# Two kinds of start in a 2,600-us transformer kernel: the second group of each feed-forward moved ahead of the first turning, and plain norms turned behind 12 products

## The diff under test

In a feed-forward's first round the first unit of group 1 goes into banks 2 and 3 before group 0 is turned, the turning uses bank 4, and the gate rows (feed-forwards 4 to 8) use banks 5 and 6, both at once. ScalarE and VectorE take the split of the ring's next unit ahead of silu and of the multiplication of group 0. Group 1 is read from banks 2 and 3, all later groups from 0 and 1. For plain norms, block 1 is turned after the first block's products with the first unit of the next phase, as it was already done for the other norms; its unit is split ahead of the norm's block.

```diff
--- before.py
+++ after.py
@@ -940,6 +940,8 @@
                     bank = ph.get("banks", (0, 2))[g % 2]
                     if g == 1:
                         settle(summed, "mods_added")
+                        if ph.get("gate"):
+                            take("gate_read", 2)
 
                     def part(u, ks, blocks):
                         wait_lo(pe, u)
@@ -1005,18 +1007,18 @@
                 u0, f = ph["u0"], ph["f"]
                 n0 = f * GROUPS
 
-                def gu(u, k0, lead, blocks=range(NB)):
+                def gu(u, k0, lead, blocks=range(NB), bank=0):
 
                     wait_lo(pe, u, lead)
                     for c in range(4):
                         for b in blocks:
-                            i = three(ps[:, b, :], HThi[:, k0 + c, b * P:(b + 1) * P], HTlo[:, k0 + c, b * P:(b + 1) * P],
+                            i = three(ps[:, bank + b, :], HThi[:, k0 + c, b * P:(b + 1) * P], HTlo[:, k0 + c, b * P:(b + 1) * P],
                                       whi[:, u % RING, c * 512:(c + 1) * 512], wlo[:, u % RING, c * 512:(c + 1) * 512],
                                       k0 + c == 0, k0 + c == DC - 1)
                     if NB - 1 in blocks:
                         i.then_inc(s_used, 1)
 
-                def turn_act(lead, ahead=False):
+                def turn_act(lead, ahead=False, bank=2):
 
                     pe.wait_ge(sem("ffn_act"), lead + (n0 + 1))
                     if not ahead:
@@ -1026,7 +1028,7 @@
                             pe.wait_ge(sem("ffn_act_lo"), lead)
                     for c in range(2):
                         for b in range(NB):
-                            i = nc.tensor.transpose(ps[:, 2, c * SEQ + b * P:c * SEQ + (b + 1) * P], av[:, b, c * P:(c + 1) * P], ident)
+                            i = nc.tensor.transpose(ps[:, bank, c * SEQ + b * P:c * SEQ + (b + 1) * P], av[:, b, c * P:(c + 1) * P], ident)
                     i.then_inc(sem("ffn_turned"), 1)
 
                 def down(u, b, c, own, first=False, last=False):
@@ -1042,17 +1044,21 @@
                     wait_lo(pe, u, lead)
                     pe.wait_ge(sem("ffn_act_lo"), g + 1)
 
-                def step(lead, first):
-
-                    pe.wait_ge(sem("ffn_act"), lead + (n0 + 1))
-                    gu(u0 + 2, 0, lead)
-                    gu(u0 + 3, 4, lead)
+                def down_step(lead, first):
+
                     down_ready(u0 + 4, lead, lead + n0)
                     for c in range(2):
                         for b in range(NB):
                             i = down(u0 + 4, b, c, 0, first and c == 0)
                     i.then_inc(s_used, 1)
                     turn_act(lead + 1)
+
+                def step(lead):
+
+                    pe.wait_ge(sem("ffn_act"), lead + (n0 + 1))
+                    gu(u0 + 2, 0, lead)
+                    gu(u0 + 3, 4, lead)
+                    down_step(lead, False)
 
                 for b in range(NB):
                     take("h_ready")
@@ -1061,16 +1067,18 @@
                         norm_turn(nb, 1)
                     take("h_ready")
                     gu(u0 + 1, 4, 0, [b])
-                turn_act(0)
+                settle(summed, "mods_added")
+                gu(u0 + 2, 0, 0, bank=2)
+                turn_act(0, bank=4)
                 if ph["gate"]:
-                    settle(summed, "mods_added")
-                    gate_rows(ph, 0, 3)
-                step(0, True)
+                    for half in range(2):
+                        gate_rows(ph, half, 5 + half)
+                gu(u0 + 3, 4, 0, bank=2)
                 if ph["gate"]:
-                    take("gate_read")
-                    gate_rows(ph, 1, 3)
+                    take("gate_read", 2)
+                down_step(0, True)
                 with pe.Fori(1, GROUPS - 2) as i:
-                    step(i, False)
+                    step(i)
 
                 L, d9, d10 = GROUPS - 2, u0 + 3 * GROUPS - 2, u0 + 3 * GROUPS - 1
                 pe.wait_ge(sem("ffn_act"), L + n0 + 1)
@@ -1089,8 +1097,6 @@
                     norm_turn(nx, 0)
                 down(d10, 1, 0, 1)
                 down(d10, 1, 1, 1, last=True).then_inc(s_used, 1)
-                if ph["gate"]:
-                    take("gate_read")
                 if ph["mods"]:
                     pe.wait_ge(s_made, made_by[f])
 
@@ -1108,11 +1114,11 @@
                 if n == 1:
                     take("vectors_copied")
 
-                nb = phases[n - 1] if n and phases[n - 1]["kind"] == "norm" and phases[n - 1]["shift"] is not None else None
+                nb = phases[n - 1] if n and phases[n - 1]["kind"] == "norm" else None
                 if kind == "norm":
                     plain = ph["shift"] is None
-                    for b in range(1 if follows(n - 1) and plain else 0, NB if plain else 1):
-                        norm_turn(ph, b)
+                    if not (follows(n - 1) and plain):
+                        norm_turn(ph, 0)
                     if phases[n - 1]["kind"] == "ffn" and phases[n - 1]["sums"]:
                         sums_of(phases[n - 1]["sums"], 3)
                 elif kind == "turn":
@@ -1348,6 +1354,7 @@
                 open_phase("act", act, n)
                 if kind == "norm":
                     for b in range(1 if follows(n - 1) else 0, NB):
+                        split.upto(first_unit[n] + 2 * b)
                         norm_block(ph, b)
                         split.upto(first_unit[n] + b + 1)
                     if ph["shift"] is None:
@@ -1371,19 +1378,19 @@
                     split.upto(first_unit[n] + RING)
                     u0, n0 = ph["u0"], ph["f"] * GROUPS
 
-                    def silu(lead):
+                    def silu(lead, bank=0):
                         act.wait_ge(s_used, lead * RING + (u0 + 2) if isinstance(lead, int) and lead == 0
                                     else lead * RING + (u0 + 1))
                         for b in range(NB):
                             scale = 1.0 if ph["rstd"] is None else ph["rstd"][:, b:b + 1]
-                            A(sg[:, b, :], ps[:, b, 0:GW], ACT.Silu, scale=scale).then_inc(sem("ffn_silu"), 1)
-
-                    def act_hi(lead, own=0):
+                            A(sg[:, b, :], ps[:, bank + b, 0:GW], ACT.Silu, scale=scale).then_inc(sem("ffn_silu"), 1)
+
+                    def act_hi(lead, own=0, bank=2):
                         act.wait_ge(sem("ffn_turned"), lead + (n0 + 1))
-                        A(AT[own][0][:], ps[:, 2, :].rearrange("p (c t) -> p c t", c=2), ACT.Copy).then_inc(sem("ffn_act_hi"), 1)
-
-                    def step(lead, first):
-                        silu(0 if first else lead)
+                        A(AT[own][0][:], ps[:, bank, :].rearrange("p (c t) -> p c t", c=2), ACT.Copy).then_inc(sem("ffn_act_hi"), 1)
+
+                    def step(lead, bank=0):
+                        silu(lead, bank)
                         split_hi(act, u0 + 3, lead)
                         act_hi(lead)
                         split_hi(act, u0 + 4, lead)
@@ -1395,19 +1402,24 @@
                         for st, name in enumerate(("c", "c_ctx")):
                             r = VEC_ROWS[name]
                             A(cond[:, :, st], vec[:, r:r + DC], ACT.Silu).then_inc(sem("conditions"), 1)
-                    step(0, True)
+                    split_hi(act, u0 + 3)
+                    silu(0)
+                    split_hi(act, u0 + 4)
+                    act_hi(0, bank=4)
                     if ph["gate"]:
-                        gate_copy(ph, 0, 3, 0.5)
-                    with act.Fori(1, GROUPS - 1) as i:
-                        step(i, False)
+                        for half in range(2):
+                            gate_copy(ph, half, 5 + half, 0.5)
+                    split_hi(act, u0 + 5)
+                    step(1, bank=2)
+                    with act.Fori(2, GROUPS - 1) as i:
+                        step(i)
                     split.at = u0 + 3 * GROUPS
-                    if ph["gate"]:
-                        gate_copy(ph, 1, 3, 0.5)
                     silu(GROUPS - 1)
                     act_hi(GROUPS - 1, 1)
                     split.upto(split.at + 1)
-                    if follows(n) and follows(n)["shift"] is not None:
-                        A(scrap[:], cc("ones"), ACT.Sqrt)
+                    if follows(n):
+                        if follows(n)["shift"] is not None:
+                            A(scrap[:], cc("ones"), ACT.Sqrt)
                         split.upto(split.at + 1)
                     if follows(n):
                         norm_block(follows(n), 0)
@@ -1754,23 +1767,30 @@
                 elif kind == "ffn":
                     split.upto(first_unit[n] + RING)
                     u0, n0 = ph["u0"], ph["f"] * GROUPS
-                    def times_up(lead):
+                    def times_up(lead, bank=0):
                         for b in range(NB):
```

(24 more changed lines are left out.)

## The program it belongs to

```python
def rmsnorm(x, g):                       # "plain" norm, first block: six of them
    y = x * rsqrt(mean(x * x, -1) + EPS)
    return y * g

def swiglu(h, w_gu, w_down):             # w_gu 1024 x 5632, w_down 2816 x 1024
    g, u = split(h @ w_gu, 2, -1)
    return (silu(g) * u) @ w_down

def first_block(x, ...):
    for l in range(2):
        x = x + 0.5 * swiglu(rmsnorm(x, g_ffn1[l]), ...)      # feed-forwards 0, 2
        x = x + hybrid_mixer(rmsnorm(x, g_mix[l]), ...)
        x = x + 0.5 * swiglu(rmsnorm(x, g_ffn2[l]), ...)      # feed-forwards 1, 3
    return rmsnorm(x, g_final)

def ffn_sublayer(h, m, g, w13, w2, base):                     # feed-forwards 4 to 8
    hn = rms_norm(h, g) * (1 + m[base + 1]) + m[base]
    return h + 0.5 * m[base + 2] * swiglu_2(hn, w13, w2)
# m = silu(cond) @ mod_w + b: 144 tiles of mod_w, multiplied and summed on GpSimd
# during feed-forwards 0 to 7
```

## The kernel as it stood

| | |
|---|---|
| median time | 2652.4 us |
| profiled execution, its span | 2648.5 us |
| PE busy | 2478.9 us (94%) |
| DVE, ACT, POOL busy | 1706.2, 1149.1, 1336.8 us |
| chain that ended last | PE 78%, DVE 9%, POOL 6%, ACT 4% |
| a turning without a wait, four products (1377.16 us, chain) | 0.44 us |
| one after a wait (1357.67 us, chain) | 1.11 us |
| next matmul after a waited turning of X (timeline) | 674.62 us |
| matmul before that turning ends (timeline) | 671.84 us |
| 12 matmuls of one block and one unit (chain, 207.90 us) | 2.76 us |
| POOL's last tile in feed-forwards 0, 3, 4, 6 ends at (timeline) | 209.2, 1308.4, 1518.7, 2047.5 us |

### Profiler output for the unedited kernel

One profiled execution on the slowest core, in us unless ns is written; L12 is line 12 of the kernel. 1 busy time (PEld: TensorE's weight loads), 2 busy tenths in 40 slices (PEclk: granted clock), 3 DMA queues, 4 the chain that ended last, 5 costly groups with the idle time before them and its releaser, 6 DMA issues.

```text
span 2648.5 us, 31149 instructions
## 1 busy us (share of the span) xinstructions
PE 2478.9 (94%) x11415; PEld 2019.8 (76%) x11415; DVE 1706.2 (64%) x1912; ACT 1149.1 (43%) x1338; POOL 1336.8 (50%) x691
## 2 busy tenths in 40 slices
PE   7998898999999899999989989989999999997998
PEld 6886677788788676778868868867778878876886
DVE  6776557777776645667777667654667567555544
ACT  4444453444443535344443444344254444454433
POOL 4994120699897212079779859920078079000000
PEclk9999999999999999999989989989999999998999
DMA  7664333666565433477757758744167567552553
GB/s 246 224 226 150 112 104 119 215 229 222 195 226 194 139 127 98 140 242 253 256 198 262 242 179 255 252 137 153 35 223 242 183 226 239 186 175 96 188 186 110
DMA packets 312483, 495.29 MB, mean 187 GB/s; under 512 B 14478, under 2 KB 221610, under 8 KB 312266
## 3 DMA queue, kind: packets, MB, share of 16 engines
q1 hardware_dynamic: 289306, 412.54, 47.2%
q0 software_dynamic: 22800, 80.54, 9.2%
q10 hardware_dynamic: 288, 1.05, 0.1%
HBM read 493.02 MB, written 1.05 MB: 187 GB/s over the span
## 4 chain that ended last, share of the span: by engine, by line
PE 78%; DVE 9%; POOL 6%; ACT 4%; issue 2%; ACTq 0%; DMA 0%; DVEq 0%; SPq 0%; PEldq 0%; PEld 0%; POOLq 0%
PE ps L780 75%; DVE wlo L453 2%; POOL arena L712 2%; POOL arena L702 2%; PE ps L1029 2%; ACT whi L440 1%; POOL arena L714 1%; PE ps L909 1%; DVE HTlo L1714 1%; POOL arena L687 1%; POOL arena L733 1%; PE ps L902 0%; DVE arena L1708 0%; ACTq L372 0%; ACT work L1318 0%
## 5 line engine op out<-in xcount | busy, mean ns | idle before, releaser
L453 DVE TENSOR_TENSOR wlo<-raw,whi 128x2048 fp32r<-128x2048 f32 (+5 forms) x405 | 1087.3, 2687 | 482.1 <-ACT whi L440 477.9
L780 PE MATMUL ps<-whi,HThi 128*128 128x512 f32 (+3 forms) x2328 | 937.9, 403 | 49.0 <-DVE HTlo L1714 17.0
L440 ACT ACTIVATE whi<-raw 128x2048 fp32r<-128x2048 f32 (+4 forms) x405 | 752.7, 1861 | 414.1 <-PE ps L780 407.7
L780 PE MATMUL ps<-wlo,HThi 128*128 128x512 f32 (+3 forms) x2328 | 916.5, 394 | 0.0
L780 PE MATMUL ps<-whi,HTlo 128*128 128x512 f32 (+3 forms) x2328 | 915.4, 393 | 0.0
L780 PEld LDWEIGHTS ps<-whi,HThi 128*128 128x128 f32 (+1 forms) x2328 | 444.8, 191 | 151.3 <-DVE HTlo L1714 20.4
L780 PEld LDWEIGHTS ps<-wlo,HThi 128*128 128x128 f32 (+1 forms) x2328 | 443.8, 191 | 94.3
L780 PEld LDWEIGHTS ps<-whi,HTlo 128*128 128x128 f32 (+1 forms) x2328 | 444.7, 191 | 84.7
L712 POOL TENSOR_TENSOR arena<-arena 128x1024 f32<-128x1024 f32 (+1 forms) x170 | 490.9, 2888 | 9.7
L702 POOL TENSOR_TENSOR arena<-arena,cond 128x1024 f32<-128x1024 f32 x184 | 441.3, 2404 | 32.2 <-DMA arena<-in_mod_w_dram 24.7
L687 POOL DMA_DIRECT2D arena<-in_mod_w_dram x144 | 114.0, 792 | 464.1 <-DVEq L372 393.6
(11 more groups left out here) (212 smaller groups left out, 1588.7 us busy)
## 6 DMA issues: line engine op xcount, KB each, us to landing
raw<-in_ffn_w_dram SPq DMA_DIRECT2D x330, 512.0 KB, 4.5
raw<-in_w_ffn_gu_dram SPq DMA_DIRECT2D x176, 512.0 KB, 4.6
arena<-in_mod_w_dram POOLq DMA_DIRECT2D x144, 512.0 KB, 4.0
raw<-in_w_ffn_down_dram SPq DMA_DIRECT2D x88, 512.0 KB, 4.3
raw<-in_w_in_dram SPq DMA_DIRECT2D x40, 1024.0 KB, 5.0
raw<-in_even_w_in_dram SPq DMA_DIRECT2D x12, 1024.0 KB, 5.1
raw<-in_conv_w_in_dram SPq DMA_DIRECT2D x12, 1024.0 KB, 5.1
raw<-in_w_out_dram SPq DMA_DIRECT2D x8, 1024.0 KB, 5.0
```

The source lines that it names most:

```text
L440: i = nc.scalar.activation(whi[0:rows, r, a:b], raw[0:rows, r, a:b], ACT.Copy)
L453: i = nc.vector.tensor_tensor(wlo[0:rows, r, a:b], raw[0:rows, r, a:b], whi[0:rows, r, a:b].bitcast(F32), ALU.subtract)
L780: return nc.tensor.matmul(o, lhsT, rhs, start=first, stop=last)
```

## A guess before measuring

TensorE was taken as the limit where the change acts, idle before first turnings and plain norms' second blocks. About 15.4 us from feed-forwards and about 4 from plain norms gave 19 us less, 2633 us, 2624 to 2643 in 8 cases of 10.

## On the chip

Change in run time: -0.17%.

The changed kernel takes 2648.4 us (median of 20 runs, 2644.5 to 2653.3) against 2653.0 us for the kernel before (20 runs, 2646.0 to 2657.0). The ratio is 0.9983 with a 95% interval of 0.9977 to 0.9990, so the change gives 4.5 us, 2.7 to 6.1. The forecast was 19 us less. The profiled execution after has a span of 2647.8 us, the one of before 2648.5. A run's time lies 1.8 us above its span, so the one after was 1.3 us above its median and the one before some 2.7 us under its own. The two traces differ by only 0.7 us; they show which waits went and came, and not the size of the gain.

The account below looks back on a forecast made before the run.

Parts of the forecast that it names:

- the second: Plain norms: products start at once, turning without a wait; 1.4 us per mixer norm, 1.1 behind dense phases, about 4 us.
- The first term, the feed-forwards: Feed-forward starts: wait hidden behind 24 matmuls; 3.4 us each in 2 and 3, 2.0 in 6 to 8, together about 15.4.
- counted the gain of both as absorbed: Feed-forwards 0 and 5: VectorE's fold waited 7.0 us for GpSimd's tiles; GpSimd starts no earlier, so their gain is absorbed.
- The strongest way to the other side: Starts: GpSimd's chain later in feed-forwards 0 to 3, VectorE's ring units late; about 2660 us; slower given 0.03.
- Its other half, GpSimd's chain starting later: Feed-forwards 0, 1, 2 and 3: the later norm block starts GpSimd's chain over a microsecond later.
- a price in feed-forward 4 alone: Feed-forward 4: must wait for the modulation sums and its third unit, and keeps about 1.9 us.

## Review

### Why the prediction was wrong

The time fell by 4.5 us (2.7 to 6.1) where 19 were forecast, 15.4 from the feed-forwards (group 1 made ahead of the first turning) and 4 from the plain norms (their second block turned behind 12 products). The step that failed is the second: that in the plain norms "the products start at once and the turning follows without a wait" and that this is worth 4 us, with nothing put down for what hangs on the later turning. The main cause of the outcome is that the norm part costs about 11 us on top of the feed-forward part, mostly because the third weight unit of the phase behind the norm comes late (the weights are split into high and low parts unit by unit, in a ring of three): with the feed-forward part alone the kernel took 2636.8 us, by the ratio 15.4 us less than before (0.9942), with both parts 2648.4 us (0.9983), and with the norm part alone it was no faster (2656.5 against 2652.8 us, ratio 1.0010, 0.9997 to 1.0023).

**The waits did go, and that was worth nothing.** TensorE's waits for X before its turnings fell from 7.6 to 0.9 us. The products started at once in the mixers, but not in feed-forward 2, where they waited 5.0 us for GpSimd's last tile. I priced the wait that ended and not what hangs on the turning. Behind the second block's turning come, in order on ScalarE and VectorE, the block's own parts, the squares, a table load, the roots, and only then the split of the third unit of the ring. In the mixer norm of layer 1 this chain took 10.8 us. The norm part lets only 36 of the 48 matmuls of the first two units run after the turning, some 7.4 us there. TensorE then waited 2.40 us for the third unit instead of 0.79, and in that execution its next 24 matmuls ran at a granted clock of 0.76 instead of 1.00, 1.6 us more. The kernel before hid the lateness twice: by 12 more matmuls after the turning and, in feed-forwards, by the idle time before the first turning, which is the very time that the other part takes away. TensorE's waits for low parts rose from 7.2 to 24.3 us (15.8 with the feed-forward part alone). With the third unit split directly behind the second block, and nothing else changed, they were 7.0 us and the kernel took 2638.8 us against 2652.8, 7 us better than the change by the ratios and 9.6 by the medians; by the traces all but 1 us of the gain had come by feed-forward 3, so where the plain norms stand. That makes the late third unit the larger part of the 11 us. The order of turning and of splits was never changed separately within the norm part.

**A loaded GpSimd makes it worse.** With three quarters of GpSimd's long additions left out, the two parts together were only 5.2 us slower than the feed-forward part alone (2620.8 and 2615.6 us). This share and that of the third unit overlap: the lightening also cut the waits for low parts, with both parts from 24.3 to 18.3 us. One piece of it is plain: TensorE may not leave feed-forward 1 before GpSimd's tiles are made, and waited 5.0 us there with both parts; with the feed-forward part alone GpSimd ended at 671.6 us, and TensorE waited 2.6 us for X instead, until 672.2. With both parts GpSimd had begun at 481.6 us, as the mixer ahead of it ended later; it was 477.5 with the feed-forward part alone and 478.4 before (1.6 us of the distance to before is TensorE's clock in that mixer). It needed 195 us instead of 193 before. As that is as long as the feed-forward itself, time lost in the mixer ahead was not won back in feed-forward 1. How the remainder divides between this hold and the VectorE instructions that are slower beside GpSimd was not separated.

**The first term, the feed-forwards, was right in its sum by luck, and not in its parts.** Alone it gave 15.4 us by the ratio (12 to 19). I took the 7.0 us that VectorE's fold waited for GpSimd's tiles for feed-forwards 0 and 5, and counted the gain of both as absorbed. Both waits lie in feed-forward 5, 0.6 us at 1681.8 and 6.4 at 1721.6:

```profile
  POOL work L714: 6.4, 1
  POOL arena L714: 0.6, 1
```

By the trace of the feed-forward part alone, feed-forward 0 kept 1.4 us. Feed-forward 5 kept 2.3: GpSimd's chain begins when the phase before closes and so moves along with what was gained earlier (it began at 1538.5 instead of 1547.3 us), and its tiles took 172.5 us instead of 174.2, so that 1.7 us of this start's own gain outlived the hold. Feed-forward 6 gave 3.9 us for 2.0, and feed-forward 7 lost 2.1 us where 2.0 were forecast as gain. There VectorE's low parts of the second block took 4.1 us instead of 1.5 and the next two unit splits 8.5 us together, where two alone take 4.6, as they now fell beside GpSimd's multiplications and additions. Feed-forward 8 lost 0.4 for 2.0. Absorption by GpSimd exists but is smaller than I had it: with GpSimd lightened the same part gave 19.2 us over the lightened kernel before, so about 4 us were absorbed, where I had taken away some 8.

**Where the rows showed it.** The strongest way to the other side that I named, ring units that come late because of VectorE, is what happened, though not with the price. Its other half, GpSimd's chain starting later, came at the kernel's start (33.9 us instead of 29.6) and behind the hold of feed-forward 1; at feed-forwards 1 and 3 GpSimd began 5.2 us behind the first block's turning in all three forms, with neither, one or both parts. The timeline of the kernel before had the third unit's low part of feed-forward 2 ending at 686.65 us, and the 48 matmuls before it ending at 687.4 us:

```profile
683.37 3.28 DVE L453 TENSOR_TENSOR wlo<-raw,whi 128x2048 fp32r<-128x2048 f32 x1 [1.44 <-ACT whi L440]
```

```profile
687.00 0.39 PE L780 MATMUL ps<-wlo,HThi 128*128 128x512 f32 x1
```

There was 0.8 us of slack where 24 matmuls with that unit were to be put. The prediction gave the third unit a price in feed-forward 4 alone. Everywhere else it took the unit for ready, though the diff moves the block ahead of it.

### What to carry to other kernels

An idle stretch that you fill with work needs its operands at its start and no longer at its end: before pricing the stretch, look up when each operand of the moved work is ready in the trace before. Moving a small step behind a block of products saves its own wait, but delays everything that is queued behind its result on the other engines in program order; look at the last item of that queue, here a weight split that had nothing to do with the norm. And time two parts of a change apart: here one alone gave 15.4 us, and both together 4.5.

### What the runs showed of the hardware

The same matmuls can run at either level of TensorE's granted clock from one execution to the next. The 20 matmuls after the index step of each mixer ran for 4.76 us in the kernel before and 6.36 us in the changed one; the granted clock of the stretch from 302 to 311 us was 0.81, where it was 1.00 from 301 to 309 us before. In the profiles of all eight kernels the time from that step to the next group of matmuls was 5.4 us in three of 16 cases and 7.0 us in thirteen, and the lightened kernel before had one of each. Two of the three quick ones were in the profiled execution of before, so the distances from it hold 3.2 us of this. All three quick ones lie in the two kernels without either part (three of their four cases, none of the other twelve), and whether the change has a hand in it is open. A step of 1.6 us between two traces can come from the clock alone. The two stretches, of before and of after:

```profile
301.00:309.00 8.00, 7.75 (x33) 1.00 0.01 3
```

```profile
302.00:311.00 9.00, 8.75 (x31) 0.81 0.01 3
```

A stretch mostly at the lower level (1.2 GHz, where the other is 2.4) came behind idle time: the granted clock was 0.54 behind 5 us of it at feed-forward 2. The Trainium skill ("TensorE: Matmul & The Clock Gate", "What's actually happening") says that "the default state is throttled, and activity releases the throttle"; the traces agree, with this number.

VectorE's split of one unit, which reads two tensors in SBUF, takes 2.28 to 2.30 us in these profiles where GpSimd is idle, and up to 5.25 us where it works. The Trainium skill ("SBUF — State Buffer", "Who interferes with whom") says that a VectorE instruction with two SBUF inputs contends with a GpSimd instruction that reads SBUF. The traces agree, with these two figures. With GpSimd's additions lightened the kernel before took 2634.8 us instead of 2653.4, though how much of this is contention and how much the waits for GpSimd's tiles the runs do not tell apart.
